# A fixed first expert whose weights are issued ahead of the routing

## The edit

Expert 0 always runs first, with 96 slots; the ranking gives it rank 0 and ranks the other seven behind it (`key` is overwritten for it). The slots of the sequence become 96, 128, 64, 96, 64, 96, 64, 64. Since the first expert is known, SyncE no longer waits for the routing before its pieces: it issues them in the order of `EARLY`, each after the tile of the convolution module that last used its space (`EARLY_WAIT`). The pieces of all other experts are issued as before, after `ord_ready`. On VectorE the first selection is made straight from the positions of expert 0, ahead of the ranking, and its half of the gathered tokens is copied right after the tables; on ScalarE the gates' Exp comes after its half of the copy. The diff, cut to its core:

```diff
-SEQ_RANK = (0, 4, 1, 5, 2, 3, 6, 7)
-SEQ_CAP = (128, 64, 96, 64, 96, 96, 64, 64)
+FIRST_EXPERT = 0
+SEQ_RANK = (0, 1, 4, 2, 5, 3, 6, 7)
+SEQ_CAP = (96, 128, 64, 96, 64, 96, 64, 64)
...
+EARLY = (0, 1, 10, 8, 2, 7, 9, 3, 4, 5, 6, 11, 12)
+EARLY_WAIT = {0: ("cg", 7), 8: ("cg", 5), 2: ("taps", 3), 7: ("taps", 5), 9: ("taps", 6), 3: ("w2", 3), 5: ("w2", 7),
+              11: ("xt2", 5)}
...
-                def free(at):
-
-                    if at >= RING_PIECES:
-                        sp.wait_ge(sem("w_used"), seq * PIECES + (LAST_OVER[at] + 1))
-                    elif begun:
-                        sp.wait_ge(sem("w_used"), seq * PIECES + (LAST_OVER[at] + 1 - PIECES))
-                    elif at == 11:
-                        filled(sp, ("xt2", 5))
...
+            def load_piece(of, at):
+
+                what, k, part = PIECE_OF[at]
+                b0, b1 = DBLK[k]
+                if what == "down":
+                    dst = piece_cols(at).rearrange("p (b n) -> p b n", b=b1 - b0)
+                    first = 2 * b0 + part * (b1 - b0)
+                    src = of[what][:, first:first + b1 - b0, :]
+                else:
+                    dst = piece_cols(at).rearrange("p (c n) -> p c n", c=4)
+                    src = of[what][:, 4 * part:4 * part + 4, 256 * b0:256 * b0 + 2 * WIDE[k]]
+                sp.dma_start(dst, src).then_inc(sem(PIECE_SEMS[PIECE_SLOT[at]][0]), 32)
+
+            def first_expert():
+
+                of = weights_of(slice(FIRST_EXPERT, FIRST_EXPERT + 1))
+                for at in EARLY:
+                    if at in EARLY_WAIT:
+                        filled(sp, EARLY_WAIT[at])
+                    if at == RING_PIECES - 1:
                         sp.wait_ge(sem("t_full4"), 1)
                         sp.wait_ge(sem("t_full5"), 1)
                         sp.wait_ge(sem("hrows_stored"), 48)
...
+                    load_piece(of, at)
+                for at in range(RING_PIECES, PIECES):
+                    sp.wait_ge(sem("w_used"), LAST_OVER[at] + 1)
+                    load_piece(of, at)
+
+            def expert(e, seq):
+
+                of = weights_of(bass.ds(e, 1))
+                for at in range(PIECES):
+                    if at >= RING_PIECES:
+                        sp.wait_ge(sem("w_used"), seq * PIECES + (LAST_OVER[at] + 1))
+                    else:
+                        sp.wait_ge(sem("w_used"), seq * PIECES + (LAST_OVER[at] + 1 - PIECES))
+                    load_piece(of, at)
+
+            first_expert()
             sp.wait_ge(sem("ord_ready"), 1)
 
             def chosen(s):
                 return sp.value_load(tint[0:1, s], min_val=0, max_val=EXP - 1)
 
-            expert(chosen(slice(2, 3)), 0, False)
...
-            act.wait_ge(sem("gate_diff"), 1)
-            a.activation(gt12[:, 0:3], v12[:, 0:3], ACT.Exp).then_inc(sem("gate_exp"), 1)
...
             moe_xg(SEQ_CAP[0], 0)
+            act.wait_ge(sem("gate_diff"), 1)
+            a.activation(gt12[:, 0:3], v12[:, 0:3], ACT.Exp).then_inc(sem("gate_exp"), 1)
             for s in range(STATIC):
...
-            then(v.scalar_tensor_tensor(out=key, in0=tile("pos")[:, 24:32], scalar=8.0, in1=eidx, op0=ALU.mult,
-                                        op1=ALU.subtract))
             v.scalar_tensor_tensor(out=posm, in0=tile("pos")[:, 0:24], scalar=1000.0, in1=mask, op0=ALU.add,
                                    op1=ALU.mult).then_inc(sem("pos_ready"), 1)
+            dve.wait_ge(sem("pos_ready"), 1)
+            v.tensor_copy(cnt, tile("pos")[:, 24:32]).then_inc(sem("pos_ready"), 1)
+            then(v.tensor_scalar(pos0, k8(posm)[:, :, FIRST_EXPERT], -1000.0, None, ALU.add))
+
+            def select(cap, at):
+
+                for b in range(BLK):
+                    ins = v.tensor_scalar(Sel[:, b, 0:cap], iota[:, 0:cap], at(b), None, ALU.is_equal)
+                ins.then_inc(sem("sel_ready"), 1)
+
+            select(SEQ_CAP[0], lambda b: pos0[:, b:b + 1])
+            dve.wait_ge(sem("pos_ready"), 2)
+            then(v.scalar_tensor_tensor(out=key, in0=cnt, scalar=8.0, in1=eidx, op0=ALU.mult, op1=ALU.subtract))
+            then(v.memset(key[:, FIRST_EXPERT:FIRST_EXPERT + 1], 1e6))
...
-            select(SEQ_CAP[0], slice(0, 1))
-            v.tensor_copy(cnt, tile("pos")[:, 24:32]).then_inc(sem("pos_ready"), 1)
+            def moe_xg(cap, n5):
+
+                dve.wait_ge(sem("t_full5"), n5 + 1)
+                v.tensor_copy(xg[:, 4:8, 0:cap], psum[5][:, 0:4 * cap].rearrange("p (c j) -> p c j", c=4)).then_inc(
+                    sem("t_free5"), 1)
+
+            dve.wait_ge(sem("acc_ready"), 6)
+            moe_xg(SEQ_CAP[0], 0)
```

More of the change, by code:

```diff
@@ L66 @@
 UNITS, STARTS, LAST_OVER, PIECE_SLOT = piece_table()
+PIECE_OF = {}
+for _k in range(4):
+    for _j in range(4):
+        PIECE_OF[UP_ORDER[_k] + _j] = (("gate", "up")[_j % 2], _k, _j // 2)
+    for _r in range(2):
+        PIECE_OF[DOWN_ORDER[_k] + _r] = ("down", _k, _r)
+EARLY = (0, 1, 10, 8, 2, 7, 9, 3, 4, 5, 6, 11, 12)
+EARLY_WAIT = {0: ("cg", 7), 8: ("cg", 5), 2: ("taps", 3), 7: ("taps", 5), 9: ("taps", 6), 3: ("w2", 3), 5: ("w2", 7),
+              11: ("xt2", 5)}
+SLOT_SEMS = ("w_slot0", "w_slot3", "mw2", "w_slot1", "w_small0", "w_slot2", "w_small1", "mw7", "mw8", "mw9", "mw10",
+             "w_small2", "mw12")
 GATE_DONE = (3, 7, 13, 17)
@@ L378, in build @@
         cmp2 = rt[:, 384:576]
+        pos0 = rt[:, 1328:1331]
         ltm = reg(20544, 64)
@@ L443, in build @@
             arrived[f"w_small{n}"] += 64
-        PIECE_SEMS = [(name, arrived[name]) for name in sorted(arrived)]
-        PIECE_SEMS += [(f"mw{s}", 0) for s in range(len(PIECE_SEMS), RING_PIECES)]
+        PIECE_SEMS = [(name, arrived.get(name, 0)) for name in SLOT_SEMS]
         def piece_cols(at):
@@ L554, in _, with weights_of @@
                         sem(REP_SEMS[n][0]), 16)
[L556 to L560, removed]
-                def free(at):
-                    if at >= RING_PIECES:
-                        sp.wait_ge(sem("w_used"), seq * PIECES + (LAST_OVER[at] + 1))
-                    elif begun:
-                        sp.wait_ge(sem("w_used"), seq * PIECES + (LAST_OVER[at] + 1 - PIECES))
-                    elif at == 11:
-                        filled(sp, ("xt2", 5))
-                    elif at == RING_PIECES - 1:
+            def weights_of(e):
+                return {"gate": i["moe_w_gate"][0, e].rearrange("a (c p) n -> p (a c) n", p=P),
+                        "up": i["moe_w_up"][0, e].rearrange("a (c p) n -> p (a c) n", p=P),
+                        "down": i["moe_w_down"][0, e].rearrange("a (b p) n -> p (a b) n", p=P)}
+            def load_piece(of, at):
[15 more added lines that the diff above has]
+                    if at == RING_PIECES - 1:
                         sp.wait_ge(sem("t_full4"), 1)
@@ L1515, in _ @@
             pe4 = bc(ej(perm), 1, [P, BLK, EXP, EXP])
-            dve.wait_ge(sem("pos_ready"), 1)
             then(v.tensor_tensor(pk, pe4, bc(k8(posm), 2, [P, BLK, EXP, EXP]), ALU.mult))
@@ L1537, in _ @@
             then(v.memset(gtab.rearrange("p k n -> p (k n)"), 0.0))
-            dve.wait_ge(sem("pos_ready"), 2)
             then(v.tensor_tensor(ej(pt1[:, 0:64]), ej(perm), k8a(cnt), ALU.mult))
@@ L1567, in _ @@
             reach()
[L1569 to L1573, removed]
             def rows_known(s, t):
@@ L1645, in moe_item @@
                 ins.then_inc(sem("selg_ready"), 1)
-                select(SEQ_CAP[min(s + 2, EXP - 1)], slice(s + 2, s + 3) if s < STATIC else bass.ds(t + EXP + 1, 1))
+                select(SEQ_CAP[min(s + 2, EXP - 1)], slot_of(slice(s + 2, s + 3) if s < STATIC else bass.ds(t + EXP + 1, 1)))
                 multiply(1)
@@ L1658, in moe_item, with slot_of @@
                 ins.then_inc(sem("ysb_hi"), 1)
-            dve.wait_ge(sem("acc_ready"), 6)
-            moe_xg(SEQ_CAP[0], 0)
+            def slot_of(at):
+                return lambda b: ptab[:, b, at]
+            dve.wait_ge(sem("crw_stored"), 32)
             dve.wait_ge(sem("t_full4"), 1)
-            select(SEQ_CAP[1], slice(1, 2))
+            select(SEQ_CAP[1], slot_of(slice(1, 2)))
             for s in range(STATIC):
```

## What the kernel has to compute

```python
D_MODEL, D_FF, N_EXPERTS, TOP_K = 1024, 2816, 8, 2

def swiglu(h, wg, wu, wd):
    return (jax.nn.silu(h @ wg) * (h @ wu)) @ wd

def moe_swiglu(h, router, wg, wu, wd):
    logits = (h @ router).astype(jnp.float32)
    top_v, top_i = lax.top_k(logits, TOP_K)
    gates = jax.nn.softmax(top_v, axis=-1)
    out = jnp.zeros_like(h)
    for e in range(N_EXPERTS):
        gate_e = jnp.sum(jnp.where(top_i == e, gates, 0.0), axis=-1)[..., None].astype(h.dtype)
        out = out + gate_e * swiglu(h, wg[e], wu[e], wd[e])
    return out

def trunk(x, ...):
    ...
        else:
            mix, cb = conformer_conv(rmsnorm(x, p['norm_mix_odd'][i]), conf_bufs[i], p, i)
            x = x + mix
            x = x + moe_swiglu(rmsnorm(x, p['norm_ffn_odd'][i]), p['moe_router'][i], ...)
    y = rmsnorm(x, p['final_norm'])
```

## The kernel as it stood

| what | value |
|---|---|
| median of 3 runs | 1395.12 us (1393.15 to 1397.7) |
| span of the profiled execution | 1393.8 us |
| TensorE busy | 1342.9 us (96%) |
| VectorE, ScalarE, GpSimd busy | 370.7, 178.1, 62.0 us |
| q1, the queue of the weights | 358.96 MB, busy 69.5% of 16 engines' span |
| HBM read | 372.41 MB |

### One profiled run, no edit

How to read it: one execution, slowest core, us unless ns; L and a number is a source line. 1 busy time by engine, 2 the same in 40 slices (tenths; PEclk the granted TensorE clock), 3 DMA queues, 4 the chain that set the end, 5 groups by cost and what they waited for, 6 DMA issues and landing times.

```text
span 1393.8 us, 18198 instructions
## 1 busy us (share of the span) xinstructions
PE 1342.9 (96%) x7707; PEld 860.1 (62%) x7707; DVE 370.7 (27%) x825; ACT 178.1 (13%) x376; POOL 62.0 (4%) x87
## 2 busy tenths in 40 slices
PE   6999998999999999989999999999999999999986
PEld 5888887888888888758755534434343443444432
DVE  3535885321111016933300010201111011011112
ACT  1231324010001001042100000000000100100002
POOL 2003310000000102000000000000000000000000
PEclk9999999999999999999999999999999999999998
DMA  8536722564546333410999999999999999999994
GB/s 265 205 124 237 263 91 91 182 202 128 176 149 211 99 121 121 128 43 16 352 402 402 402 397 398 392 402 394 405 399 393 403 392 404 387 377 404 390 404 196
DMA packets 169666, 381.48 MB, mean 274 GB/s; under 512 B 7660, under 2 KB 63516, under 8 KB 169530
## 3 DMA queue, kind: packets, MB, share of 16 engines
q1 hardware_dynamic: 161571, 358.96, 69.5%
q0 software_dynamic: 3184, 11.40, 2.7%
q10 hardware_dynamic: 4834, 9.99, 2.2%
HBM read 372.41 MB, written 9.01 MB: 274 GB/s over the span
## 4 chain that ended last, share of the span: by engine, by line
PE 88%; DVE 6%; DMA 3%; SPq 1%; issue 1%; ACT 1%; ACTq 0%; DVEq 0%
PE ps L1711 30%; PE ps L2176 16%; PE ps L2241 13%; PE ps L2191 8%; PE ps L2201 4%; DVE region L1415 3%; PE ps L1937 3%; PE ps L2252 2%; DMA big<-in_moe_w_down_dram 1%; PE ps L2133 1%; PE ps L2095 1%; PE ps L2144 1%; PE ps L2218 1%; DMA big<-in_w_in_even_dram 1%; PE ps L1720 1%
## 5 line engine op out<-in xcount | busy, mean ns | idle before, releaser
L1711 PE MATMUL ps<-big 128*128 128x264 f32 x1376 | 314.9, 391 | 3.4 <-DMA big<-in_w_in_even_dram 3.4
L1711 PEld LDWEIGHTS ps<-big 128*128 128x128 f32 x1376 | 264.3, 193 | 50.2 <-DMA big<-in_w_in_even_dram 3.5
L2176 PE MATMUL ps<-big,region 128*64 128x384 f32 (+3 forms) x1200 | 217.7, 459 | 6.5 <-DMA big<-in_moe_w_gate_dram 3.5
L2176 PEld LDWEIGHTS ps<-big,region 128*64 128x64 f32 (+1 forms) x1200 | 115.5, 147 | 104.3 <-issue 62.1
L1711 PE MATMUL ps<-region,big 128*128 128x264 f32 x704 | 160.0, 390 | 3.7 <-ACT region L965 3.7
L2241 PE MATMUL ps<-big,region 128*64 128x512 f32 (+1 forms) x608 | 157.6, 609 | 2.2 <-DMA big<-in_moe_w_down_dram 1.6
L1711 PEld LDWEIGHTS ps<-region,big 128*128 128x128 f32 x704 | 134.4, 192 | 27.3 <-issue 4.1
L2191 PE MATMUL ps<-big,region 128*64 128x384 f32 (+1 forms) x720 | 111.0, 460 | 0.0
L2241 PEld LDWEIGHTS ps<-big,region 128*64 128x64 f32 (+1 forms) x608 | 50.5, 146 | 95.0 <-issue 91.3
L2191 PEld LDWEIGHTS ps<-big,region 128*64 128x64 f32 x720 | 51.3, 137 | 56.6 <-issue 49.0
L1626 DVE TENSOR_TENSOR region<-region,ps 128x384 f32<-128x384 f32 (+1 forms) x24 | 12.1, 520 | 225.5 <-PE ps L2176 225.5
(11 more groups left out here) (371 smaller groups left out, 1032.0 us busy)
## 6 DMA issues: line engine op xcount, KB each, us to landing
big<-in_moe_w_up_dram SPq DMA_DIRECT2D x48, 1536.0 KB
big<-in_moe_w_gate_dram SPq DMA_DIRECT2D x40, 1536.0 KB
big<-in_moe_w_down_dram SPq DMA_DIRECT2D x40, 1536.0 KB
big<-in_w_in_even_dram SPq DMA_DIRECT2D x10, 2048.0 KB
big<-in_moe_w_gate_dram SPq DMA_DIRECT2D x16, 1024.0 KB
big<-in_moe_w_up_dram SPq DMA_DIRECT2D x16, 1024.0 KB
big<-in_moe_w_down_dram SPq DMA_DIRECT2D x16, 1024.0 KB
region<-in_moe_w_gate_dram SPq DMA_DIRECT2D x8, 1536.0 KB
```

Of the source, the lines that this page charges most:

```text
L1711: ins = mm(ps[:, 0:T], w[:, c, cols:cols + P], src[:, c, :], start=c == 0, stop=c == nk - 1)
L2176: ins = mm(out, xg[:, 4 * j + c, 0:cap], w[:, c, r, :], start=j + c == 0, stop=j + c == 4)
```

## Measured

The edit cost 0.57% of the run time.

The changed kernel takes 1404.19 us (median of 4 runs, 1402.24 to 1405.03) against 1395.48 us before (median of 4 runs): ratio 1.0057, 95% interval 1.0034 to 1.008. It is slower by 0.6%. The profiled execution has a span of 1400.5 us against 1393.8.

The account below looks back on a forecast made before the run. The prediction took the mixture stage to be bound by the weight stream, not TensorE: 1395 us before, plus about 7 us for 3 MB of stream, less 1 or 2 for avoided ring waits, gave 1401 us, range 1391 to 1409.

Parts of the forecast that it names:

- the early bytes would be lost again: Mixture's weight ring: about 14 MB or 35 us of stream issued early is lost, the ring holding at most half an expert.
- the end of the second place is the hinge: Mixture, after the 96- and 128-slot places: the stream stops on a full ring until 671 + 95 + 123 = 889 us.
- The scatter of the 96-slot expert: First place of the mixture: 98 us for a 96-slot expert, without a scatter about 95.
- The size: End of the kernel: later by about 3 MB / 0.397 = 7 us, less 1 or 2 for avoided ring waits.
- the 123 us of the 128-slot place: Second place of the mixture: TensorE's time there, 123 us, in the sum 671 + 95 + 123 = 889 us.
- TensorE would start 1 us sooner: Start of the mixture: first selection some 2 us earlier, but the gather waits for token rows, so TensorE starts near 671.
- The strongest way to be wrong: Mixture's end: the stream catches up, TensorE's 690 us from 671 plus 16 us tail give about 1378 us; faster had 0.16.

## Looking back

### Why the prediction was right

**The main cause.** The change is slower because of its slot order, not because of its early issue. With 96 and 128 slots in the first two places TensorE uses weights more slowly than DMA brings them (95 and 127 us per expert against 87), the ring of half an expert stands full, and the stream idles: 295 GB/s instead of 400 through the 127 us of the 128-slot place. In the old order without the early issue the 128-slot place starts on a nearly empty ring, the stream runs at 400 GB/s through it, and the next two slow places in a row, the fifth and sixth, cost about 2 us of stream. At 889 us 192.1 MB of weights are still to come, against 189.9 before; from there the stream runs without a gap at 397 GB/s to the end, and nothing can make up for it. The slot order alone, put into the kernel before, took 1410.79 us (ratio 1.0112); the early issue alone, with the old order, took 1392.43 us (0.9984); the changed kernel with its 128-slot place moved from second to third took 1393.15 us (0.9984). The Trainium skill, Perfetto Trace Analysis, section Optimization Strategy, says that interleaving stretches in which different engines are the most contended may improve performance; the last of these runs, with a 64-slot place between those of 96 and 128 slots, agrees, 11 us below the changed kernel.

**That the early bytes would be lost again: right.** The prediction held that some 35 us of stream issued ahead would buy nothing, since the ring can't be more than half an expert ahead of TensorE. With the old order the early kernel brought 13 MB from 600 to 660 us and then moved 295 instead of 400 GB/s through its first place. It left that place at 791 us, as the kernel before did, with 1.2 MB of the lead left, and was 0.2% faster in the end.

**That the end of the second place is the hinge: right; that it came at 889 us: luck.** The prediction counted the rest of the stream from the moment at which the second place ends, since the ring is full there for the last time, and put that moment at 671 + 95 + 123 = 889 us. It came at 888.85. Two terms were 4 us off and cancelled: the mixture began at 666.65 instead of 671, for the most part not because of the change (below), and the 128-slot place took 126.7 instead of 123 us. The scatter of the 96-slot expert ahead of it was counted as 3 us; its 24 matmuls take 6.0 us in that place. The bytes were right: 192.1 of 276.8 MB were still to come, so 84.7 MB had moved, and the prediction had 86.5 less 2 to 3. With the slot order alone the place ended at 897 us with the same 192.1 MB to come, and the span grew by 8.3 us, from 1400.5 to 1408.8.

**The size: 6 us forecast, 8.7 measured.** The forecast was 3 MB or 7 us, less 1 or 2 us that the kernel before loses later. In the profiled executions the stream is 2.2 MB behind when the second place ends, its last piece is issued 5.9 us later, and the spans differ by 6.7 us. The kernel before does lose about 2 us between 1200 and 1250 us, where its two 96-slot places in a row fill the ring (379 GB/s), but from 889 us to the end the two streams average the same 397 GB/s, so on the whole nothing is given back. The medians, 1404.19 and 1395.48 us, lie further apart than these spans, and the mixture alone, from its first matmul to the end, takes 733.8 instead of 722.0 us: the profiled execution of the changed kernel, the fastest of its four, had a head start of 4 us. The term that was too small is the 123 us of the 128-slot place. Its missing 3.7 us go straight into the end, and 6 + 3.7 would have been near the 8.7 measured.

**That TensorE would start 1 us sooner: right for the change, but hidden.** In the profile it starts 5.1 us sooner. From the first gather matmul to the first product it is 6.5 instead of 7.5 us; the other 4.1 us were there before the gather began, and a kernel with the same early issue started at 670.88 us. They go with the granted clock of the first 150 us: 0.93 before and 0.94 and 0.93 in the two kernels that started at 670.31 and 670.88 us, 0.97 in the two that started at 666.65 us. The largest piece is a run of 96 matmuls near 110 us, long before the first early piece at 593 us. The kernel before, then the changed kernel (timeline of TensorE: start, length, matmuls; then a window of all engines, in which the third number from the end is the granted clock):

```profile
110.72 24.39 PE L1711 MATMUL ps<-big 128*128 128x264 f32 x96
...
109.00:118.00 9.00, 9.00 (x32) 7.49 (x32) 0.52 (x2) 0.39 (x1) 3.81 (x2) 0.62 0.49 189
```

```profile
108.12 21.63 PE L1723 MATMUL ps<-big 128*128 128x264 f32 x96
...
109.00:118.00 9.00, 9.00 (x42) 7.70 (x41) 1.59 (x2) 0.78 (x2) 3.49 (x2) 1.00 0.81 273
```

A clock of 1.00 is 2.4 GHz; 0.62 means that most of the 9 us ran at the lower level, 1.2 GHz. In the 14 us ahead of it TensorE was busy for 12.89 us in both, so why the clock fell in one and not in the other stays open.

**The strongest way to be wrong, TensorE setting the end at 1378 us: it did not happen.** Moving one place, with TensorE's work unchanged, moved the time by 11 us, so the total of its work isn't the limit. It does set the pace up to the last moment at which the ring is full; from there on DMA sets it.

**What the early issue is worth.** In the changed order it is worth 4.7 us of the mixture (738.5 against 733.8 us from first matmul to end), because the first place no longer waits for its first pieces: without it that place took 99.8 us, with it 95.5. In the old order, where the first place takes 119.9 us with the early issue and without it, it is worth 0.7 us.

### What to carry to other kernels

A prefetch can give no more than the buffer holds, and only if the consumer uses it up before it next stands at a full buffer; find the last moment at which the producer waits for room, and count the bytes that are left from there. Where consumers of unequal pace share one stream, a quick one ahead of a long one makes room in the buffer that the stream fills again during the long one; the order 96, 64, 128 against 96, 128, 64 was worth 11 us at the same work. To see which side holds a queue of this kind, look at how long an issue takes.

### What the runs showed of the hardware

The issue of one piece on SyncE's queue took 0.39 us in most cases while the ring was the limit, and 1.7 to 6.1 us while DMA was; that it then waits for room in the DMA queue is the reading that fits, not something a run isolated. DMA's busy share alone hides the change from one to the other for a while: before the change, most issues from 1185 to 1241 us already took 0.39 us, and the share of 1200 to 1250 still read 1.00, at 379 GB/s.
